# A two-layer hybrid decoder on one core: the order of transfers, splits and squares at its start, and of norm and stores at its end

**Profile.** One profiled execution on the slowest core, in us unless ns is written; L12 is line 12 of the kernel. 1 busy time (PEld: TensorE's weight loads), 2 busy tenths in 40 slices (PEclk: granted clock), 3 DMA queues, 4 the chain that ended last, 5 costly groups with the idle time before them and its releaser, 6 DMA issues.

```text
span 2092.4 us, 33797 instructions
## 1 busy us (share of the span) xinstructions
PE 2067.2 (99%) x11997; PEld 1698.2 (81%) x11997; DVE 1204.9 (58%) x1876; ACT 889.3 (43%) x1402; POOL 18.9 (1%) x18
## 2 busy tenths in 40 slices
PE   7999999999999999999999999999999999999998
PEld 6887787788888888888888777777888888888887
DVE  6858876656655544443267787765656555444332
ACT  5656634344444332322255664443544443323222
POOL 3000000000000000000000000000000000000000
PEclk9999999999999999999999999999999999999999
DMA  6233332234333333333343233322334323333331
GB/s 173 67 86 83 84 74 72 65 95 122 104 108 100 92 101 91 101 96 92 86 119 92 76 81 74 75 68 69 112 111 121 102 83 99 101 96 96 94 99 60
DMA packets 360693, 194.61 MB, mean 93 GB/s; under 512 B 29660, under 2 KB 350792, under 8 KB 360520
## 3 DMA queue, kind: packets, MB, share of 16 engines
q1 hardware_dynamic: 355704, 185.15, 31.9%
q10 hardware_dynamic: 4816, 7.21, 1.1%
HBM read 190.24 MB, written 2.10 MB: 92 GB/s over the span
## 4 chain that ended last, share of the span: by engine, by line
PE 86%; DVE 6%; ACT 3%; issue 3%; DMA 0%; DVEq 0%; ACTq 0%; SPq 0%
PE PS L623 24%; PE PS L625 23%; PE PS L624 23%; PE PS L657 4%; DVE st L1669 1%; PE PS L878 1%; ACT wH L1047 1%; PE PS L917 1%; PE PS L898 1%; PE PS L709 1%; PE PS L711 1%; PE PS L710 1%; DVE dec L1632 1%; PE PS L883 1%; DVE dec L1617 0%
## 5 line engine op out<-in xcount | busy, mean ns | idle before, releaser
L1047 ACT ACTIVATE wH<-raw 128x1024 fp32r<-128x1024 f32 (+3 forms) x382 | 376.7, 988 | 843.1 <-PE PS L625 780.3
L623 PE MATMUL PS<-hH,wH 128*128 128x512 f32 x1568 | 618.4, 394 | 1.7 <-DVE gate L1413 1.7
L625 PE MATMUL PS<-hH,wL 128*128 128x512 f32 x1568 | 610.7, 389 | 0.0
L624 PE MATMUL PS<-hL,wH 128*128 128x512 f32 x1568 | 610.5, 389 | 0.0
L1449 DVE TENSOR_TENSOR wL<-raw,wH 128x1024 fp32r<-128x1024 f32 (+3 forms) x382 | 434.8, 1140 | 214.3 <-ACT wH L1047 213.6
L623 PEld LDWEIGHTS PS<-hH,wH 128*128 128x128 f32 x1568 | 294.3, 188 | 66.2 <-issue 3.0
L625 PEld LDWEIGHTS PS<-hH,wL 128*128 128x128 f32 x1568 | 294.3, 188 | 62.1
L624 PEld LDWEIGHTS PS<-hL,wH 128*128 128x128 f32 x1568 | 294.5, 188 | 61.3 <-issue 1.9
L1413 DVE TENSOR_TENSOR gate<-PS,rh 128x512 f32<-128x512 f32 x92 | 63.6, 691 | 172.3 <-PE PS L625 171.7
L625 PE MATMUL PS<-fH,wL 128*128 128x512 f32 x352 | 136.9, 389 | 0.0
L623 PE MATMUL PS<-fH,wH 128*128 128x512 f32 x352 | 136.9, 389 | 0.0
(11 more groups left out here) (357 smaller groups left out, 2970.3 us busy)
## 6 DMA issues: line engine op xcount, KB each, us to landing
raw<-in_w_in SPq DMA_DIRECT2D x106, 512.0 KB, 3.9
raw<-in_ffn_w_in SPq DMA_DIRECT2D x88, 512.0 KB, 3.8
raw<-in_xa_w_kv SPq DMA_DIRECT2D x32, 512.0 KB, 4.0
raw<-in_ffn_w_out SPq DMA_DIRECT2D x32, 512.0 KB, 3.8
raw<-in_w_mix_out SPq DMA_DIRECT2D x16, 512.0 KB, 3.9
raw<-in_xa_w_q SPq DMA_DIRECT2D x16, 512.0 KB, 4.0
raw<-in_xa_w_o SPq DMA_DIRECT2D x16, 512.0 KB, 3.8
raw<-in_ffn_w_out SPq DMA_DIRECT2D x16, 384.0 KB, 3.3
```

Source lines behind the costliest of these rows:

```text
L623: nc.tensor.matmul(o, w0, xh(k0 + k), start=(first and k == 0), stop=False)
L624: nc.tensor.matmul(o, w0, xl(k0 + k), start=False, stop=False)
L625: ins = nc.tensor.matmul(o, w1, xh(k0 + k), start=False, stop=(last and k == kts - 1))
L1047: nc.scalar.activation(weights_of(n, wH, NS), weights_of(n, raw, NR), ACT.Copy).then_inc(*did("scalar", "hi", n))
```

**Timings so far.**

- median of 3 runs: 2093.71 us (2093.51 to 2095.34)
- the profiled execution: 2094.16 us, span 2092.4 us
- TensorE busy: 2067.2 us, 99% of the span
- VectorE, ScalarE, GpSimd busy: 1204.9, 889.3 and 18.9 us
- mean granted clock of TensorE: 0.997

**Task.**

```python
for l in range(DEPTH):                       # DEPTH = 2
    h = rms_norm(x, mix_norm[l])
    z = h @ w_in[l]                          # q, k/v ranks, gates, the gMLP's u and v, ...
    ...
    x = x + (g_a * y_a + g_b * y_b + g_c * y_c) @ w_mix_out[l]
    h = rms_norm(x, xa_norm[l]);  x = x + cross_attn(h, m, ...)
    h = rms_norm(x, ffn_norm[l])
    gt, up = jnp.split(h @ ffn_w_in[l], 2, axis=-1)
    x = x + (jax.nn.silu(gt) * up) @ ffn_w_out[l]
return rms_norm(x, final_norm)
```

**Modification.**

1. *Transfers.* SyncE waits for x's first quarter before it goes on to the weights.
2. *Split of the first unit.* h of tiles 2 and 3 is no longer split before the loop, nor in the last stage of a layer, but at the top of the loop, behind weight 0's split and ahead of weight 1's. ScalarE copies tiles 0, 2 and 4 of x, VectorE 1, 3, 5, 6 and 7.
3. *Squares.* ScalarE squares tile 0; GpSimd takes tiles 1 to 6 and starts only when two weights have their low parts and all of x is there.
4. *Products of ones.* TensorE multiplies a tile of ones by itself, without use, 9 times before x's first quarter, 8 times before the second and 6 times behind the last transpose.
5. *Last norm.* The norm's matmuls are made in two parts that add up in PSUM: the sum over tiles 0 to 6 ahead of the transposes, the squares of tile 7 behind the first four groups. VectorE's last sum goes.
6. *Stores.* SyncE issues three stores and half of the fourth, ScalarE the other half.
7. *Tables.* ScalarE loads two activation tables ahead of need.

```diff
@@ sync
             sp.dma_start(*quarter(1)).then_inc(sem("x_in1"), 16)
+            sp.wait_ge(sem("x_in0"), 16)
             sp.sem_inc(sem("weights_low"), NR)
...
             ends("sync")
+            for i in range(TT - 1):
+                sp.wait_ge(*after(None, "otok", i, 0))
+                sp.wait_ge(*after(None, "otok", i, 1))
+                sp.dma_start(*stored(i, 0, DM)).then_inc(sem("out_stored"), 16)
+
+            sp.wait_ge(*after(None, "otok", TT - 1, 1))
+            sp.dma_start(*stored(TT - 1, 512, DM)).then_inc(sem("out_stored"), 16)
@@ gpsimd
-            for kt in range(KT - 1):
-                pool.wait_ge(*after(None, "x0", kt))
-                if kt:
+            pool.wait_ge(sem("weights_low"), NR + 2)
+            pool.wait_ge(*after(None, "sq", "start", 0))
+            pool.wait_ge(*after(None, "x0", KT - 1))
+            for kt in range(1, KT - 1):
+                if kt > 1:
                     pool.wait_ge(*own(None, "gpsimd"))
...
@@ tensor
+            def busy(n):
+
+                for _ in range(n):
+                    nc.tensor.matmul(PS[:, 7, 0:P], ones[:], ones[:], start=True, stop=True)
+
+            pe.wait_ge(*after(None, "ones_set"))
+            busy(9)
             pe.wait_ge(sem("ident_in"), 16)
             for kt in range(KT):
+                if kt == 2:
+                    busy(8)
...
-            pe.wait_ge(*after(None, "x0", KT - 2))
+            busy(6)
+            pe.wait_ge(*after(None, "x0", KT - 4))
             pe.wait_ge(*after(None, "x0", KT - 1))
...
+            norm_bank = take(None, ("nrm", "final"), ("std", "final"), keep=True)
+            pe.wait_ge(*after(None, "sqs", "mix", KT - 2))
+            for q in range(TT):
+                nc.tensor.matmul(norm_bank[:, q:q + 1], sqs[:, q * P:(q + 1) * P], ones[:, 0:1], start=(q == 0), stop=False, skip_group_check=True)
             for i, g in [(0, 0), (1, 0), (2, 0), (3, 0), (0, 1), (1, 1), (2, 1), (3, 1)]:
-                if (i, g) == (TT - 1, 1):
...
+                if (i, g) == (0, 1):
+                    pe.wait_ge(*after(None, "sq", "final"))
...
@@ scalar
+            nc.scalar.preload_act_table_set("silu_and_others")
             x_in(0)
             high_in(0)
             high_in(1)
-            for kt in (2, 4, 6):
+            square_of(None, "start", 0)
+            for kt in (2, 4):
                 x_in(kt)
-            high_in(2)
-            high_in(3)
...
                 split(l, 0)
+                act.wait_ge(*before(l, "ev", "fo", 3))
+                act.wait_ge(*after(None, "x0", KT - 4))
+                act.wait_ge(*after(None, "x0", KT - 1))
+                for k in (2, 3):
+                    high(l, "mix_last", k, col("mix_norm", k))
                 split(l, 1)
...
@@ vector
-            for kt in (3, 5, 7):
+            for kt in (3, 5, 6, 7):
                 x_in(kt)
-            low_in(2)
-            low_in(3)
...
                 weight_low(l, 0)
+                for k in (2, 3):
+                    low_x(l, "mix", k, "mix_last", col("mix_norm", k))
                 weight_low(l, 1)
...
-                            if k < KT // 2:
+                            if k < 2:
                                 low_x(l, "mix", k, "mix", col("mix_norm", k))
...
-            dve.wait_ge(*after(None, "sq", "final"))
-            dve.wait_ge(*own(None, "vector"))
-            V.tensor_tensor(sqs[:], sqs[:], sq[:, (KT - 1) % 2, :], ALU.add).then_inc(*did("vector", "sqs", "final"))
```

More of the change, by code:

```diff
@@ L478, in quarter, with stored @@
             return xin[:, :, c], a["x"][0].rearrange("(i p) d -> p i d", p=P)[:, :, c]
+        def stored(i, c0, c1):
+            return out[0, i * P:(i + 1) * P, c0:c1], otok[:, i, c0:c1]
         def transfers(n):
@@ L547, in _ @@
             starts("gpsimd")
-            nc.gpsimd.memset(ones[:], 1.0).then_inc(*did("gpsimd", "ones"))
-            for kt in range(KT - 1):
-                pool.wait_ge(*after(None, "x0", kt))
-                if kt:
+            nc.gpsimd.memset(ones[:], 1.0).then_inc(*did("gpsimd", "ones_set"))
+            pool.wait_ge(sem("weights_low"), NR + 2)
[3 more added lines that the diff above has]
+                if kt > 1:
                     pool.wait_ge(*own(None, "gpsimd"))
[L554 to L557, removed]
+                nc.gpsimd.tensor_tensor(sq[:, 0, :], xT[:, kt, :], xT[:, kt, :], ALU.mult).then_inc(*did("gpsimd", "sq", "start", kt))
+                pool.wait_ge(*own(None, "gpsimd"))
+                nc.gpsimd.tensor_tensor(sqs[:], sqs[:], sq[:, 0, :], ALU.add).then_inc(*did("gpsimd", "sqs", "start", kt))
             layers("gpsimd")
@@ L981, in _ @@
             readers[:] = [last_reader.get(b) for b in range(8)]
+            norm_bank = take(None, ("nrm", "final"), ("std", "final"), keep=True)
+            pe.wait_ge(*after(None, "sqs", "mix", KT - 2))
+            for q in range(TT):
+                nc.tensor.matmul(norm_bank[:, q:q + 1], sqs[:, q * P:(q + 1) * P], ones[:, 0:1], start=(q == 0), stop=False, skip_group_check=True)
             for i, g in [(0, 0), (1, 0), (2, 0), (3, 0), (0, 1), (1, 1), (2, 1), (3, 1)]:
-                if (i, g) == (TT - 1, 1):
-                    o = take(None, ("nrm", "final"), ("std", "final"), keep=True)
-                    pe.wait_ge(*after(None, "sqs", "final"))
+                if (i, g) == (0, 1):
+                    pe.wait_ge(*after(None, "sq", "final"))
                     for q in range(TT):
-                        ins = nc.tensor.matmul(o[:, q:q + 1], sqs[:, q * P:(q + 1) * P], ones[:, 0:1], start=True, stop=True)
+                        ins = nc.tensor.matmul(norm_bank[:, q:q + 1], sq[:, (KT - 1) % 2, q * P:(q + 1) * P], ones[:, 0:1], start=False, stop=True, skip_group_check=True)
                     ins.then_inc(*did("tensor", "nrm", "final"))
@@ L1050, in residual @@
                 act.wait_ge(*after(l, "ev", last_unit, j))
-                if which != "mix" or j < KT // 2:
+                if which != "mix" or j < 2:
                     high(l, which, j, col({"mix": "mix_norm", "xa": "xa_norm", "ffn": "ffn_norm"}[which], j))
@@ L1063, in _ @@
                 split(l, 0)
+                act.wait_ge(*before(l, "ev", "fo", 3))
[3 more added lines that the diff above has]
+                    high(l, "mix_last", k, col("mix_norm", k))
                 split(l, 1)
                 act.wait_ge(*earlier(l, "vector"))
-                act.wait_ge(*after(None, "x0", KT - 2))
-                act.wait_ge(*after(None, "x0", KT - 1))
                 for k in (4, 5):
@@ L1335, in _ @@
             ends("scalar")
+            nc.scalar.preload_act_table_set("sqrt_and_others")
             for kt in range(KT):
-                act.wait_ge(*after(None, "ev", "fo", kt) if kt >= KT // 2 else (sem("mix_h_ready"), L * KT + kt + 1))
+                act.wait_ge(*after(None, "ev", "fo", kt) if kt >= 2 else (sem("mix_h_ready"), L * KT + kt + 1))
                 if kt == KT - 1:
@@ L1350, in _ @@
                 nc.scalar.activation(otok[:, i, 0:512], bank("out_t", i, 0), ACT.Copy, scale=rft[:, i:i + 1]).then_inc(*did("scalar", "otok", i, 0))
[L1351 to L1356, removed]
+            act.wait_ge(*own(None, "scalar"))
+            act.dma_start(*stored(TT - 1, 0, 512)).then_inc(sem("out_stored"), 16)
+            act.wait_ge(sem("out_stored"), 16 * (TT + 1))
         @block.vector
```

**Effect.** Run time stayed within half a per cent, up by 0.18%.

| | before | changed |
|---|---|---|
| median | 2093.88 us (20 runs, 2093.49 to 2095.50) | 2097.88 us (20 runs, 2096.78 to 2098.85) |
| the profiled execution | 2094.16 us, span 2092.4 | 2096.78 us, span 2095.0 |

The ratio is 1.0018, 95% interval 1.0011 to 1.0024: slower by 4.0 us, just inside the 4.2 us (0.2%) that the prediction counted as the same. The interval leaves out 1, so the change does slow the kernel, if only a little. The forecast was 2096.1, the range 2087.0 to 2098.4.

What follows compares the result with a forecast made beforehand. TensorE, busy 99% of the span, bounds the kernel, so only its idle stretches count. Start +0.5, clock +2.4, loop's return +0.5, end -1.0 give +2.4 on 2094.16, 2096.56; median 0.45 lower: 2096.1, range 2087.0 to 2098.4.

Steps and rivals of the forecast that it cites:

- x's second quarter: Start: with the weights held back, x's second quarter lands by 8.9 instead of 9.6, transposes 0.7 us earlier (bounds nothing to 1.0).
- sum ready: First norm: the sum of squares TensorE needs is ready on VectorE at 43.4, against 42.90 when TensorE takes it before.
- start, up to the norm: Start to first norm: TensorE arrives at 35.2, waits 8 us for the sum of squares; net +0.5 us.
- clock: TensorE's clock falls in the wait before the first norm, costing +2.4 us (bounds 0 to 3.2).
- loop's return: Layer 2's start: weight 1 stands behind two low parts of x, so TensorE's second unit is late: +0.5 us (0 to 1.3).
- end, norm: End of the kernel: the last norm in two parts, the first ahead of the transposes, saves 1.0 us (0.5 to 1.3).
- stores, behind the root: End: which queue issues the stores is priced at 0 (bounds 0.3 us either way).
- B: Rival, VectorE's list: only tiny operations with two SBUF inputs wait for GpSimd; sum at 41.3, 2094.1 us; chance 0.13.
- C: Rival, VectorE's list: tiny operations don't wait for GpSimd; 2087.3 us, or 2089.7 if the clock drops; chance 0.31.
- D: Rival, VectorE's list: one tiny operation passes per GpSimd gap; sum ready at 44.7, +4.6, 2098.3 us; chance 0.13.
- E: Rival, start: transposes don't raise the clock, first product at 14.9, everything 1.5 later, 2097.6 us; chance 0.03.
- the products of ones therefore cost and win nothing: Start: TensorE's wait of up to 8 us covers them; without that cover they are worth 2.4 us.

Runs made afterwards that it cites:

- the first experiment: The changed kernel with GpSimd squaring and summing only tiles 1 and 6, tiles 2 to 5 left out of the sum: 2087.96 us.
- ones in the wait: The changed kernel with 27 unused products of ones ahead of the first norm in both layers: 2101.71 us.
- squares shared: The changed kernel with ScalarE squaring tiles 1, 2 and 4, GpSimd doing the rest, and the last sum between weights 4 and 5: 2090.59 us.
- the same, h 2 and 3 as before: The shared-squares kernel with h of tiles 2 and 3 split as in the kernel before and tile 4's square back on GpSimd: 2091.59 us.
- GpSimd early: The changed kernel with GpSimd beginning at tile 1's arrival, as in the kernel before: 2093.43 us.

**Why the prediction was right, and where it was not.**

| step | predicted | measured |
|---|---|---|
| x's second quarter | 8.9 | 9.8 |
| 24 transposes | 3.3 | 2.84 |
| first product | 13.4 | 14.51 |
| weight 3's low part done | 26.4 | 27.05 |
| GpSimd done | 35.1 | 35.71 |
| sum ready | 43.4 | 43.34 |
| start, up to the norm | +0.5 | +0.50 |
| clock | +2.4 | +2.40 |
| loop's return | +0.5 | +0.58 |
| end, norm | -1.0 | -1.07 |
| stores, behind the root | 0 | +0.20 |
| median against the profiled execution | -0.45 | +1.10 |

The mechanism was right: GpSimd's instructions and VectorE's alternate whole by whole, tiny ones too, the sum eats what the start wins, and TensorE's wait drops the clock. That the sum came out to 0.1 us owes something to two errors that cancel: everything was 0.6 later than I had it, and VectorE's list was further when GpSimd ended (at line 1536 instead of 1530). The clock's +2.40 is met to the hundredth by chance too: 5.25 - 12 x 0.227 is 2.5 and not the 2.4 of the prediction, and the table further down shows 2.4 to 3.3 for waits of 3 us and more.

**Rivals.** B (only two-input tiny operations wait) falls by the copies, 2.60 instead of 0.65; in no run did a tiny operation with a scalar have to start beside GpSimd, so for those it stays open. The Trainium skill (SBUF — State Buffer, "SBUF: two separate sides") gives the exclusive lock to VectorE's instructions with two SBUF inputs or in a two-port mode; the trace agrees for two inputs, the sum of two tiles (1.26 at line 1533). The one-input copy waited as well (1.26 at 1513), but which mode the copies ran in no run here shows. C falls with B; that its time was the right one for the case that the list isn't disturbed is seen in the first experiment, 2087.96 against 2087.3. D falls: more than one tiny operation passes in a gap (at 30.72 to 30.80 the copy of line 1513 ends and line 1516 goes through). E falls: at 2.84 us the transposes ran at the high pace throughout, and in the run without the products of ones too the first products behind the transposes are 0.23 apart (17.07, 17.30). That its time, 2097.6, is the nearest of all to the median is luck.

**What failed.** First, "the products of ones therefore cost and win nothing: the wait covers up to 8 us". They win 2.1, since the cover lies on TensorE and the chain that decides runs through the transposes to VectorE. My rival E, where later transposes make everything later, had it right; the two sentences contradict each other. Second, x's second quarter: holding the weights back doesn't bring it forward, in none of the runs (9.5 to 10.4 wherever the transposes waited for it). That it landed at the end "nothing" of my bounds put the first product at 14.51, just beyond my 14.4; the wait took it up. The stores were not tried by themselves: behind the root the last norm alone, with the old stores, has 8.37, before has 8.28 and the change 8.48, so their price of 0 is neither shown nor refuted.

**Why the median is 1.8 above the forecast.** The terms are right to 0.2 us in the profiled execution. But that one was the fastest of the 20 runs, while that of before was 0.28 slower than the median of its runs, and I had set the median 0.45 below. The price of the clock isn't one number: from the norm to the spread, 6.39 in before, it took

| | wait before the norm | norm to spread | lost |
|---|---|---|---|
| ones in the wait | 0.82 | 6.48 | 0.1 |
| squares shared | 1.05 | 6.48 | 0.1 |
| the same, h 2 and 3 as before | 1.47 | 8.06 | 1.7 |
| GpSimd early | 3.09 | 9.68 | 3.3 |
| h 2 and 3 split as before | 6.42 | 9.69 | 3.3 |
| no wait of SyncE | 6.84 | 9.02 | 2.6 |
| no ones | 6.85 | 9.46 | 3.1 |
| the change | 6.86 | 8.79 | 2.4 |

Of the five executions that waited 3 us or more, the change's profiled one lost least. Its 20 runs fit: the four with a mean clock of 0.998 have 2097.2 on average, the eight with 0.996 have 2098.3. I had taken one stretch's price as the price and left its spread (0 to 3.2 in my bounds) to the range alone. That the other runs' slow stretches are longer is concluded from their mean clock; only profiled executions show them.

**What to carry to other kernels.**

Before an engine is started earlier, follow what its next common point needs back through the other engines: here the gain of 4 us in front could not get past a sum that two engines make in turns. Work moved to GpSimd "in the shade" cost VectorE here up to a whole instruction's time for an instruction of GpSimd's, however small VectorE's own were; keep GpSimd quiet beside long lists of tiny operations, or give its work to an engine that waits. A wait that covers one engine's time doesn't cover what feeds the chain on another, and a stall of a few us on TensorE is to be priced with a fall of its clock, as a spread and not as one figure.

**What the runs showed of the hardware that was not expected.**

One-input copies of 8 columns wait for GpSimd as two-input operations do: 2.60 us for eight instead of 0.65. A copy from PSUM did not wait: in the kernel before, VectorE's at 14.41 takes 0.69 although GpSimd's square runs from 13.99 to 15.03, so the prediction's "do not run side by side" does not hold for every operation.

The clock can fall after TensorE has work again: with a wait of 3.09 it read 1.00 up to 40, 0.77 from 40 to 41, where the norm runs, and 0.50 from 41 on, and with one of 1.47 it fell at 41 to 42, 2 us behind the norm's start at 39.50.

The granted clock that the profile shows for the first 15 us doesn't fit what runs there. Windows of the kernel without products of ones and of the change, each over its 24 transposes:

```profile
10.20:15.10 4.90, 4.88 (x24) 1.00 0.78 286
```

```profile
9.86:12.70 2.84, 2.84 (x26) 1.00 1.05 376
```

Both read 1.00, and one takes 1.7 times as long. In this stretch the pace of the instructions told more than the clock that the profile shows.
